# The front of the second block as one interleaved section, and idle products before waits of TensorE

### What is the reference?

```python
def rms_norm_2(x, w):
    x32 = x.astype(jnp.float32)
    y = x32 * lax.rsqrt(jnp.mean(x32 * x32, axis=-1, keepdims=True) + NORM_EPS)
    return (y * w.astype(jnp.float32)).astype(x.dtype)

def second_block(x, c, ctx, c_ctx, ...):        # x: rms_norm(x, final_norm) of the first block
    ...
        hx = modulate_2(rms_norm_2(xs, norm1_w[l]), sh1x, sc1x)
        hc = modulate_2(rms_norm_2(cs, norm1_w[l]), sh1c, sc1c)
        oc, ox = hybrid_mixer_2(hc @ w_in[l], hx @ w_in[l], ...)
    ...

def prep(cols):                                 # of hgrn2_branch
    q, i, g, f_fwd, f_bwd = cols
    ...
        log_f = to_heads(hgrn2_log_forget(f_logit, lb_d), HG_HEADS)
        per_dir.append((q, -jnp.expm1(log_f), v, log_f))

def step(state, inp):                           # of gla_chunk_scan
    ...
    state = jnp.exp(last)[..., None] * state + jnp.einsum('bhsd,bhse->bhde', k_dec, vc)
```

### What was edited?

- `stats` is split into parts that can be placed apart. The squares are taken in two halves, each as soon as its half of x is there, and the meetings between a residual addition (or a feed-forward part) and the norm behind it are gone.
- The turned sums of pair 5 come after the norm that they stood before; those of pairs 6 and 7 are placed within the new front. The second context is fetched within the second feed-forward part.
- `second_front` replaces the sections from the end of that feed-forward part up to the first recurrence. The context is squared, scaled and gated first; x's final norm and its second norm run beside that, the sums of the second stand between gate products 3 and 4; the small projection follows the context's gate products; the states stand between x's gate products and between the q, g, z products. The context's gate values have buffers of their own.
- `keep_busy(n)` issues n products of the identity with itself into a PSUM bank whose contents are not read. They are put before and after waits of TensorE, most of them in the first block's state-space part.

```diff
@@ -242,6 +242,11 @@
     roots_known, roots_spread = signal("roots_known"), signal("roots_spread")
     uses["known"], uses["spread"] = 0, 0
+    def keep_busy(n, bank=7):
+        for _ in range(n):
+            mm(psum[bank][:, 0:P], ident, ident)
...
@@ -257,41 +262,59 @@
         uses["roots"] += roots
         return before
-    def stats(src, dst, sq, rstd, *arrival):
+    def stats_parts(src, dst, sq, rstd, arrivals=(), free=(), bank=0, busy=None):
         uses["stats"] += 1
         u = uses["stats"]
-        q0, s0, r0 = rooted(1, 1, 1)
-
-        def on_act():
-            for sem, val in arrival:
-                act.wait_ge(sem, val)
-            act.activation(sq, src, ACT.Square).then_inc(sq_done, 1)
+        q0, s0, r0 = rooted(2, 1, 1)
+        def squares():
+            for half in range(2):
+                if arrivals:
+                    act.wait_ge(*arrivals[half])
+                act.activation(sq[:, 4 * half:4 * half + 4, :], src[:, 4 * half:4 * half + 4, :],
+                               ACT.Square).then_inc(sq_done, 1)
+        def roots():
             act.wait_ge(sum_done, s0 + 1)
-            act.activation(rstd, psum[0][:, 0:T], ACT.Sqrt, bias=eps, scale=1.0 / D).then_inc(std_done, 1)
-
-        def on_pe():
-            pe.wait_ge(sq_done, q0 + 1)
+            act.activation(rstd, psum[bank][:, 0:T], ACT.Sqrt, bias=eps, scale=1.0 / D).then_inc(std_done, 1)
+        def sums():
             if r0:
                 pe.wait_ge(std_done, r0)
-            product(psum[0][:, 0:T], [(ones, sq[:, k, :]) for k in range(KB)]).then_inc(sum_done, 1)
-
-        def on_dve():
+            if free:
+                pe.wait_ge(*free)
+            if busy is not None:
+                keep_busy(4, busy)
+            for k in range(KB):
+                if k % 4 == 0:
+                    pe.wait_ge(sq_done, q0 + k // 4 + 1)
+                ins = mm(psum[bank][:, 0:T], ones, sq[:, k, :], start=k == 0, stop=k == KB - 1)
+            ins.then_inc(sum_done, 1)
+            if busy is not None:
+                keep_busy(18, busy)
+        def scale():
             dve.wait_ge(std_done, r0 + 1)
             dve.reciprocal(rstd, rstd).then_inc(V.sem, V.one())
             dve.wait_ge(V.sem, V.n)
             dve.tensor_tensor(dst, src, rep(rstd, KB), MUL).then_inc(scaled, 1)
-        on_act()
-        on_pe()
-        on_dve()
+        return u, squares, sums, roots, scale
+    def stats(src, dst, sq, rstd, arrivals=(), free=(), busy=None):
+        u, squares, sums, roots, scale = stats_parts(src, dst, sq, rstd, arrivals, free, 0, busy)
+        squares()
+        roots()
+        sums()
+        scale()
...
@@ -309,6 +332,10 @@
                 act.activation(dst[:, k, :], dst[:, k, :], ACT.Identity, scale=gain[:, k, col:col + 1],
                                bias=mod[:, shift * KB + k, col:col + 1]).then_inc(normed_done, 1)
+        return on_dve, on_act
+    def modulated(dst, norm, mod, shift, scale, col):
+        on_dve, on_act = modulated_parts(dst, norm, mod, shift, scale, col, uses["stats"])
         on_dve()
         on_act()
         return uses["normed"]
...
@@ -359,6 +386,7 @@
         on_pe()
         on_dve()
+        return (((added, base + KB // 2), (added, base + KB)), (added, base + KB - 1))
@@ -408,7 +436,7 @@
     def turned_columns(pair, w):
         at = T + 32 * pair + 16 * w
-        return psum[(7, 6)[pair] if pair < 2 else 3][:, at:at + 16]
+        return psum[(5, 6)[pair] if pair < 2 else 3][:, at:at + 16]
     def background_turn_pe(pair):
         pe.wait_ge(summed, sums_after[(pair + 1) * 2 * KB - 1])
@@ -482,7 +510,7 @@
         pool.sem_inc(sem_, BASE)
     ffn_base = [BASE, 0, 0]
-    def ffn(name, h, ntiles, gate, mod, body, pairs):
+    def ffn(name, h, ntiles, gate, mod, body, pairs, beside=None):
         sil = arena[:, r_at[0]:r_at[0] + 3 * T].rearrange("p (n t) -> p n t", n=3)
         raw = arena[:, r_at[0] + 3 * T:r_at[0] + 6 * T].rearrange("p (n t) -> p n t", n=3)
@@ -614,6 +642,9 @@
             act.sem_inc(freed[(first + ntiles - 1) % SLOTS], 1)
         def on_pool():
+            if beside:
+                pool.wait_ge(in_split, nth)
+                beside()
             background_pool(*pairs)
         def on_dve():
@@ -627,18 +658,17 @@
                 for _ in range(pieces * (m + 1) // blocks - pieces * m // blocks):
                     next(background)
             dve.wait_ge(down_done, base + blocks)
+            x_known = []
             for j in range(KB):
                 dve.scalar_tensor_tensor(x[:, j, :], psum[4 + j // 2][:, (j % 2) * T:(j % 2 + 1) * T],
                                          mod[:, gate * KB + j, 0:1], x[:, j, :], MUL, ADD).then_inc(V.sem, V.one())
+                x_known.append((V.sem, V.n))
+            return x_known[3], x_known[7]
         on_pool()
         on_pe()
         on_act()
-        on_dve()
-        for pair in range(*pairs):
-            background_turn_pe(pair)
-            background_turn_dve(pair)
-        meet()
+        return on_dve()
...
@@ -783,12 +813,14 @@
             act.activation(root, psum[0][:, 0:24], ACT.Sqrt, bias=eps, scale=1.0 / 64).then_inc(std_done, 1)
         def on_pe():
+            keep_busy(4)
             for i in range(3):
                 pe.wait_ge(sq_done, q0 + i + 1)
                 for n in range(4):
                     c = 4 * i + n
                     ins = mm(psum[0][:, 2 * c:2 * c + 2], sq[:, c * P:(c + 1) * P], halves)
             ins.then_inc(sum_done, 1)
+            keep_busy(8)
             pe.wait_ge(roots_known, k0 + 1)
             for i in range(3):
                 for n in range(4):
@@ -983,7 +1015,9 @@
         def turn_pe():
             background_turn_pe(0)
             background_turn_pe(1)
-            pe.wait_ge(conv_silu, 6)
+            for j in range(6):
+                pe.wait_ge(conv_silu, j + 1)
+                keep_busy(4)
             for n in range(NT):
                 for j in range(4):
                     ins = pe.transpose(psum[n][:, j * P:(j + 1) * P], xc[:, j, n * P:(n + 1) * P], ident)
@@ -1026,6 +1060,8 @@
             dve.tensor_tensor(wend, wend, dt, MUL).then_inc(wend_done, 1)
         def on_pe():
+            keep_busy(16)
+            pe.wait_ge(sums_biased, 2)
             pe.wait_ge(dtA_done, 1)
             for i, lhs in enumerate((after_[0], after_[1], ones)):
                 ins = mm(psum[5][:, i * 64:(i + 1) * 64], lhs, dtA)
@@ -1137,6 +1174,9 @@
                 cols = slice(n * P, (n + 1) * P)
                 for d in range(2):
                     turn = 2 * c + d
+                    if c:
+                        pe.wait_ge(y_done, 4 * c)
+                    keep_busy(8)
                     pe.wait_ge(steps_in, 4 * turn + 4)
                     for half in range(2):
                         if turn:
@@ -1156,10 +1196,10 @@
                     for e in range(4):
                         ins = mm(psum[2 + d][:, e * P:(e + 1) * P], G[d][:, e, :, :].rearrange("p g c -> p (g c)"), tri[d])
                     ins.then_inc(ce_out, 1)
-                pe.wait_ge(m_done, 4 * c + 4)
-                pe.wait_ge(ce_done, 2 * c + 2)
-                if c:
-                    pe.wait_ge(y_done, 4 * c)
+                for d in range(2):
+                    keep_busy(4)
+                    pe.wait_ge(m_done, 4 * c + 2 * d + 2)
+                    pe.wait_ge(ce_done, 2 * c + d + 1)
                 for h in range(8):
                     g, e, pp = h // 4, h % 4, slice(64 * (h // 4), 64 * (h // 4) + 64)
                     pairs = []
@@ -1209,8 +1249,10 @@
         def on_pe():
             for g in range(2):
+                keep_busy(6)
                 pe.wait_ge(sq_done, q0 + g + 1)
                 product(psum[g][:, 0:T], [(ones, sq[:, 2 * g + k, :]) for k in range(2)]).then_inc(sum_done, 1)
+            keep_busy(12)
         def on_dve():
             for g in range(2):
@@ -1228,20 +1270,23 @@
     ssm_norm()
     pe.wait_ge(y_normed, 4)
     pe.wait_ge(std_done, uses["roots"])
-    residual(feats, lambda j: (START["hyo"] + j // TB, (j % TB) * P), mods[0], 2)
-    meet()
+    x_added, bank_read = residual(feats, lambda j: (START["hyo"] + j // TB, (j % TB) * P), mods[0], 2)
     take.at = 0
     h = take(KB * T).rearrange("p (k t) -> p k t", k=KB)
     sq, rstd = norm_room()
-    stats(x, h, sq, rstd)
+    stats(x, h, sq, rstd, x_added, bank_read, busy=2)
     modulated(h, "norm_ffn0", mods[0], 3, 4, 0)
-    ffn("ffn0", h, NFFN, 5, mods[0], SLOTS, (2, 5))
+    x_added = ffn("ffn0", h, NFFN, 5, mods[0], SLOTS, (2, 5))
+    for pair in range(2, 5):
+        background_turn_pe(pair)
+        background_turn_dve(pair)
     sq, rstd = norm_room()
-    stats(x, h, sq, rstd)
+    act.wait_ge(sums_biased, 5)
+    stats(x, h, sq, rstd, x_added, busy=2)
     modulated(h, "norm_mix1", mods[1], 0, 1, 0)
     meet()
     mark1 = take.at
@@ -1306,20 +1351,19 @@
     background = background_dve(5, 6)
     shortconv()
```

(253 more changed lines are left out.)

50 lines of the change are left out of this document (7 added, 43 removed).

### What does the profiler show before the change?

The page is one execution under the profiler, slowest core; times in us unless marked ns, Lnnn a source line. Parts: engine busy times, 40 slices in busy tenths (PEclk is TensorE's granted clock), DMA queues, the critical chain, the costliest instruction groups (busy, mean ns, idle before and its releaser), DMA issues. The chain is left out here.

```text
span 2150.8 us, 23721 instructions
## 1 busy us (share of the span) xinstructions
PE 1882.1 (88%) x9678; PEld 1543.1 (72%) x9678; DVE 1216.3 (57%) x1879; ACT 581.7 (27%) x701; POOL 108.2 (5%) x252
## 2 busy tenths in 40 slices
PE   7998688799989979994989878779798789989996
PEld 2674456699978869994868556369788678878885
DVE  2437632699926369883111375746767264567884
ACT  1112110433310034322314221120001053456662
POOL 0210000011100000000000240000000000000000
PEclk9998567899969989996869898968989889999998
DMA  9760000488827427761004100100000053558891
GB/s 399 275 246 1 0 1 26 192 325 321 315 101 267 193 96 290 279 257 56 1 0 175 60 1 1 59 1 1 1 1 1 1 232 133 222 225 323 339 355 69
DMA packets 39553, 313.89 MB, mean 146 GB/s; under 512 B 4385, under 2 KB 4385, under 8 KB 20897
## 3 DMA queue, kind: packets, MB, share of 16 engines
q1 hardware_dynamic: 20736, 243.35, 29.0%
q0 software_dynamic: 18720, 69.21, 8.9%
HBM read 311.50 MB, written 1.05 MB: 145 GB/s over the span
## 5 line engine op out<-in xcount | busy, mean ns | idle before, releaser
L151 PE MATMUL bank<-arena,ring 128*128 128x256 f32 (+2 forms) x1520 | 383.6, 416 | 23.2 <-ACTq L224 7.0
L151 PE MATMUL bank<-arena 128*128 128x128 f32 (+5 forms) x2140 | 339.6, 317 | 62.9 <-DVE arena L1056 12.7
L151 PEld LDWEIGHTS bank<-arena,ring 128*128 128x128 f32 x1520 | 291.1, 197 | 112.4 <-issue 53.9
L151 PEld LDWEIGHTS bank<-arena 128*128 128x128 f32 (+3 forms) x2140 | 276.3, 202 | 112.9 <-issue 32.6
L151 PE MATMUL bank<-ffn_in_parts,gate_up_high 128*128 128x512 f32 x704 | 248.4, 395 | 0.0
L2428 DVE TENSOR_TENSOR expert_low<-ring,expert_high 128x2048 fp32r<-128x2048 f32 x96 | 215.4, 2286 | 46.8 <-ACT expert_high L2424 46.8
L151 PE MATMUL bank<-ffn_in_parts,ring_low 128*128 128x256 f32 x704 | 197.4, 280 | 0.0
L2424 ACT CAST expert_high<-ring 128x2048 fp32r<-128x2048 f32 x96 | 178.4, 1911 | 61.8 <-PE bank L151 59.1
L151 PE MATMUL bank<-par,arena 128*128 128x1 f32 (+6 forms) x856 | 168.6, 340 | 30.1 <-ACTq L224 14.3
L151 PEld LDWEIGHTS bank<-par,arena 128*128 128x128 f32 (+1 forms) x856 | 146.9, 262 | 56.7 <-issue 22.8
L406 DVE SCALAR_TENSOR_TENSOR arena<-arena,silu_c 128x1024 f32<-128x1024 f32 x126 | 156.4, 1280 | 10.9 <-DMA arena<-back 10.8
(11 more groups left out here) (304 smaller groups left out, 2417.6 us busy)
## 6 DMA issues: line engine op xcount, KB each, us to landing
ring<-stream SPq DMA_DIRECT2D x43, 3072.0 KB, 10.8
ring<-moe SPq DMA_DIRECT2D x96, 1024.0 KB, 4.9
arena<-back POOLq DMA_DIRECT2D x128, 512.0 KB, 4.9
par<-params SPq DMA_DIRECT2D x1, 2818.0 KB, 17.5
ring<-stream SPq DMA_DIRECT2D x1, 2048.0 KB, 25.2
x<-xin SPq DMA_DIRECT2D x1, 1024.0 KB, 5.1
arena<-ctx SPq DMA_DIRECT2D x1, 1024.0 KB, 7.1
arena<-ctx POOLq DMA_DIRECT2D x1, 1024.0 KB, 5.1
```

Source lines behind the costliest of these rows:

```text
L151: return pe.matmul(out_, lhsT, rhs, start=start, stop=stop, **kw)
```

### How long did it take before?

| | us |
|---|---|
| median of 3 runs | 2156.06 |
| lowest and highest | 2155.62, 2160.19 |
| the profiled execution | 2152.99 |
| its span | 2150.8 |
| PE busy in it | 1882.1 (88%) |
| DVE busy | 1216.3 (57%) |
| ACT busy | 581.7 (27%) |
| mean granted clock of PE | 0.888 |

### Did it help?

| | before | after |
|---|---|---|
| median | 2155.84 us (4 runs, 2154.88 to 2160.19) | 2057.48 us (4 runs, 2052.17 to 2066.01) |
| span of the profiled execution | 2150.8 us | 2056.9 us |
| mean granted clock of PE | 0.888 | 0.930 |

The account below looks back on a forecast made before the run. TensorE was taken to bound the feed-forward and expert parts, and after the change the second block's front once gates run. Savings of 60 (front), 8 (pair 5), 5 (norms) and 5 (idle products) sum to 78 us: 2078 us, range 2057 to 2098.

Parts of the forecast that it names:

- The front was to give 60 us: Second block's front, from the feed-forward part's end to the first recurrence: 242 us falls to 182, giving 60 us.
- The forecast's mechanism: Second block's front: norms no longer hold up TensorE, which bounds the front once the gates run.
- a start of norms, taken as 24 us: Front's start: the context's norm, then x's final norm and pair 7's turned sums take about 24 us.
- the forecast's 158: Front from the gates on: gate and q, g, z products, projection, second norm's sums, six states and the end.
- instead of 125: Front: gate products of context and x and those of q, g, z, 192 records each at 41.6 us, 125 in all.
- The small projection: Front: estimated at 8 us at the full clock, a little over half of its 13.8 us before.
- Six states: Front: estimated at 19 us at the full clock, with half the decay product's 2.07 us expected there.
- the forecast's strongest way to a slower kernel: Some 290 idle products delay work 0.26 us each, ScalarE's gates hold the front: 2166 us; slower by over 0.2%, chance 0.02.
- Pair 5 and the norms behind residual additions: Pair 5's turned sums moved behind the norm save about 8 us; meetings and halved squares at four norms about 5.
- idle products, "for perhaps 5 us net": State-space part, clock 0.61: idle products raise the clock but stand in TensorE's queue, perhaps 5 us net.

### Why the time fell more than forecast

Forecast were 2078 us, 78 below the kernel before; measured were 2057.5, down from 2155.8, which is half a microsecond above the lower end of the range of 2057 to 2098. The main cause of the gain is the new front of the second block: with the old front put back alone, the kernel took 2113.3 us, 55.8 more, and the traces show 244.2 us for the front before and 183.1 after. The second cause is the idle products: with all of them left out, the kernel took 2074.1 us, 16.6 more.

The 93.9 us between the two spans divide, by the timelines, into 61.1 for the front (60 forecast), 17.1 for pair 5 and the norms (10.6, 2.6 and 3.9, explained below; 13 forecast), 15.9 for idle products (5 forecast), and next to nothing behind the front. The 15.9 are 13.4 in the first block's state-space part, 1.6 at the norm behind it and 2.4 in the stretch up to the short convolution's end, which without idle products lasts 339.0 us as before, less 1.5 ahead of the first turned sums.

- **The front was to give 60 us and gave 61.1.** The forecast's mechanism came out: a start of norms, taken as 24 us, which took 25.0, and then TensorE without a wait. From the gates on, PE was busy 157.6 of 158 us, the forecast's 158, at a clock of 0.96. By the two timelines the norms and meetings ahead of the gates gave 29.3 us, the context's gates and four states together 20.2, the part of q, g, z with the last two states 7.2, and the small projection 4.2.
- **That the 158 us came out so closely is partly luck.** The three sets of 192 products took 129.2 us instead of 125: the forecast priced all by the q, g, z set (41.6 us), where in the kernel before those of the gates took 44.0 and 44.7. The small projection took 9.5 us (start to start) instead of 8: the granted clock was 0.73 there, though TensorE had no wait ahead of it. Six states took 15.4 us instead of 19, which evened it out.
- **Two parts of the front were put back alone.** With the context's four states issued in a row again, the front took 20.8 us more: they took 28.2 us instead of 10.3, emptied TensorE's queue by their waits and ran with a decay product of 2.08 us instead of 1.02. Finishing x's second norm before the gates cost 6.9 us by the times, with overlapping intervals, and 10.3 in the trace.
- **ScalarE did not hold the front, and the idle products cost less than they gave.** These two made up the forecast's strongest way to a slower kernel. ScalarE finished the context's gates at 1013.7 us, 2.7 us after the first product of x's gates had begun. One column group of the gate functions takes it 5.9 us, TensorE 7.0. Two of ScalarE's table loads, of 1.28 us each, stand in each group. The idle products are 246, not some 290, and take 0.24 us each at the full clock (16 records in 1.95 us); they add 29.8 us to TensorE's busy time.

```profile
1013.08 0.63 ACT L1453 ACTIVATE arena<-arena 128x512 f32<-128x512 f32 x1 [0.90 <-DVE arena L1464]
```

- **Pair 5 and the norms behind residual additions were to give 8 and 5 us.** Put back ahead of the norm with their meeting, the turned sums of pair 5 made the gap between the residual addition and the second feed-forward's first product 10.6 us longer in the trace; the timed difference, 4.7 us, is too small against the spread to confirm that size. The sums themselves take 10 us. The norm there gave 2.6 us without them, of which 0.8 is less wait for the halved squares, and the norm ahead of the first feed-forward 3.9 us with its meeting gone and no idle product.
- **The step that missed: idle products, "for perhaps 5 us net".** They gave three times that. Without any of them the kernel took 16.6 us more; added alone to the kernel before, in the first block only, they saved 17.3 us. In the state-space part the granted clock was 0.58 before and 0.88 after. The 64 records of one token half's outputs fell from 19.7 to 11.6 us. The forecast charged idle products with TensorE time and credited little for the clock. But there PE's waits were already paid for, and idle records mostly fill them: in 116 us there are 670 records against 355 in 130 us, and the busy time rose only from 92.1 to 103.7 us. Not all of them gain: those ahead of the first turned sums cost 1 to 2 us.

Before the change TensorE paused for 1.6 to 5.1 us ahead of products in that part, and the products behind a pause took about twice their time: 2.07 us for 2 records of 512 columns, 1.12 with idle records between. Before and after, the clock is one of two levels, 1.2 or 2.4 GHz, and a mean such as 0.58 is their mixture. The Trainium skill, page "TensorE: Matmul & The Clock Gate", section "What's actually happening", says that "the default state is throttled, and activity releases the throttle"; by that rule products of no use should raise the clock as well as useful ones do. The trace agrees: with idle products and a few split waits as the only additions to the kernel before, 0.58 became 0.88, and the split waits without idle products left the part at 129.3 us.

The spans differ by 93.9 us and the medians by 98.4 because of which executions were profiled: that of before ran 2.9 us below its median (2152.99 against 2155.84), that of after 1.4 us above (2058.91 against 2057.48).

### What carries over to other kernels?

Where a stage's products wait for other engines in turns of a few microseconds, read the granted clock of that stage before sizing anything: at 0.6, as here, the busy time itself is inflated, and idle products in the waits can give back more than they cost. Where the order allows it, real work does this better: of the front's 61 us, 20.8 hang on states placed between long products and 10.3 (by the trace) on a norm placed there, so that the queue never emptied. Price such a front as TensorE's queue plus the chain that must end before the first product, and price each set of products by its own row, as the clock can be low without a wait, here 0.73 in the small projection.

### What did the runs show of the hardware that was not expected?

The clock that idle products hold is not the same in every execution of the same code. In the execution profiled with the states in a row, the unchanged state-space part took 122.7 us from the turned sums to the out-projection, in all other kernels with idle products 114.5 to 116.0. The difference sits in one stretch. PE's timeline, then busy times of that stretch (last three columns: clock, DMA share, GB/s), in that execution:

```profile
282.72 17.73 PE L151 MATMUL bank<-arena 128*64 128x128 f32 x64 [0.54 <-DVE arena L1163]
```

```profile
284.00:300.00 16.00, 16.00 (x57) 7.58 (x56) 0.00 (x0) 0.00 (x0) 0.00 (x0) 0.55 0.00 0
```

The changed kernel's own execution has 0.89 there:

```profile
284.00:300.00 16.00, 14.79 (x82) 9.37 (x82) 4.67 (x10) 0.00 (x0) 0.00 (x0) 0.89 0.00 1
```

And in the execution profiled with x's second norm ahead:

```profile
284.00:300.00 16.00, 14.69 (x96) 9.76 (x95) 5.41 (x12) 1.20 (x2) 0.00 (x0) 1.00 0.00 0
```

With the same records ahead of them the 64 products took 17.7 us in one execution and 11.6 in the changed kernel's. That a clock lost in this way is also what widened the spread of the changed kernel's times, from 5.3 us before to 13.8, is likely: its fastest run has the highest mean clock (0.933 at 2052.2 us) and its slowest the lowest (0.927 at 2066.0 us). But no second profile of the changed kernel shows where it was lost.

Other unchanged code differs between executions as well. Behind the front, where the changed kernel and the four runs with the old front, pair 5 ahead, the states in a row and the norm ahead have the same code, the time to the end is 937.3 to 943.8 us. The front itself took 183.1 us in two kernels and 186.2 in the one with pair 5 ahead of the norm. So a few microseconds between two traces show an effect of the code only where they lie in the rows that the edit touched.
